# Grouping the attention scores and the state-space outputs by half instead of alternating the halves

## What was changed

Both kinds of step issue the same matmuls on the same data in another order. In Y, all twelve matmuls of g2 = 0 come before those of g2 = 1, and the three of one group follow each other; the semaphore y_ready rises after each half, and ScalarE's copy of a bank waits for that bank's half alone. In S, all four matmuls of head 0 come before those of head 1; s_ready rises after each head, VectorE's bias of a head waits for that head alone, and a head of the next step waits only until its own bank was read.

```diff
@@ -1352,40 +1352,31 @@
             pe.wait_ge(state_done, b + 1)
             for g2 in range(2):
                 round_free("Y", b, g2)
-            for jj in range(4):
-                j = 4 * b + jj
-
-                def out_and_rows(g2):
-                    return bank[round_bank("Y", b, g2)][:, jj * P:(jj + 1) * P], slice(g2 * NS, (g2 + 1) * NS)
-
-                for g2 in range(2):
-                    o, r = out_and_rows(g2)
-                    nc.tensor.matmul(o, Mt[:, 2 * j + g2, :], u8[:, 2 * j + g2, :], start=True, stop=False)
-                for g2 in range(2):
-                    o, r = out_and_rows(g2)
+                for jj in range(4):
+                    j = 4 * b + jj
+                    g = 2 * j + g2
+                    r = slice(g2 * NS, (g2 + 1) * NS)
+                    o = bank[round_bank("Y", b, g2)][:, jj * P:(jj + 1) * P]
+                    nc.tensor.matmul(o, Mt[:, g, :], u8[:, g, :], start=True, stop=False)
                     nc.tensor.matmul(o, CL[r, 0, j, GH:], tr[r, j, :], start=False, stop=False)
-                for g2 in range(2):
-                    o, r = out_and_rows(g2)
                     last = nc.tensor.matmul(o, CL[r, 1, j, GH:], ti[r, j, :], start=False, stop=True)
-                    if jj == 3:
-                        last.then_inc(y_ready, 1)
+                last.then_inc(y_ready, 1)
 
         def scores(m):
 
-            if m:
-                pe.wait_ge(s_biased, 2 * m)
-            else:
-                pe.wait_ge(proj_taken, 2 * N_IN)
-            for nn in range(2):
-                n = 2 * m + nn
-                for a in range(2):
-                    for kv in range(NKV):
-                        r = slice(kv * HD, (kv + 1) * HD)
+            for kv in range(NKV):
+                if m:
+                    pe.wait_ge(s_biased, 2 * m + kv - 1)
+                else:
+                    pe.wait_ge(proj_taken, 2 * N_IN)
+                r = slice(kv * HD, (kv + 1) * HD)
+                for nn in range(2):
+                    n = 2 * m + nn
+                    for a in range(2):
                         o = bank[kv][:, (2 * nn + a) * P:(2 * nn + a + 1) * P]
                         last = nc.tensor.matmul(o, qT[r, n, 2 * a:2 * a + 2, :].rearrange("p g q -> p (g q)"),
                                                 kTp[r, n * CHUNK:n * CHUNK + P], start=True, stop=True)
-                        if nn == a == 1:
-                            last.then_inc(s_ready, 1)
+                last.then_inc(s_ready, 1)
 
         def transposes_p(m):
             pe.wait_ge(p_done, m + 1)
@@ -1863,7 +1854,7 @@
         def y_out(b):
 
             for g2 in range(2):
-                act.wait_ge(y_ready, 2 * b + 2)
+                act.wait_ge(y_ready, 2 * b + g2 + 1)
                 dst = u8[:, :, :].rearrange("p (j g) c -> p g j c", g=2)[:, g2, 4 * b:4 * b + 4, :]
                 act.activation(dst, bank[round_bank("Y", b, g2)][:, :].rearrange("p (j c) -> p j c", j=4),
                                ACT.Copy).then_inc(y_taken, 1)
@@ -2524,7 +2515,7 @@
             if m >= 2:
                 dve.wait_ge(pt_ready, 2 * m - 2)
             for kv in range(NKV):
-                dve.wait_ge(s_ready, 2 * m + 2)
+                dve.wait_ge(s_ready, 2 * m + kv + 1)
                 dve.scalar_tensor_tensor(sco[m % 2][:, kv, :, :, :].rearrange("p n a k -> p n (a k)"),
                                          bank[kv][:, :].rearrange("p (n k) -> p n k", n=2), HD ** -0.5,
                                          biast[:, kv, :].unsqueeze(1).to_broadcast([P, 2, 256]),
```

## What the kernel has to compute

```python
x = x + 0.5 * swiglu(rms_norm(x, ff1_norm), ff1_w_gate, ff1_w_up, ff1_w_down)
proj = rms_norm(x, mix_norm) @ w_in                  # q | k | v | u
...
scores = einsum('bnqkgd,bnskd->bkgnqs', q, k_win) * HEAD_DIM ** -0.5 - slopes * dist
m = maximum(max(scores), sink)
p = exp(scores - m)
p = p / (sum(p) + exp(sink - m))
attn = einsum('bkgnqs,bnskd->bnqkgd', p, v_win)
...
states = associative_scan(lam_bar, u @ b_bar)        # 32 groups x 64 complex states
y = real(einsum('blgp,ghp->blgh', states, c)) + d_skip * u
ssm = gelu(y) * sigmoid(gelu(y) @ w_glu + b_glu)
...
x = x + concat(rms_norm(attn), rms_norm(ssm)) @ w_out
x = x + 0.5 * swiglu(rms_norm(x, ff2_norm), ff2_w_gate, ff2_w_up, ff2_w_down)
```

## The kernel as it stood

| what | value |
|---|---|
| time, median of 3 runs | 1693.03 us (1692.54 to 1699.73) |
| profiled execution, its own time | 1692.54 us |
| span of its profile | 1690.9 us |
| mean granted TensorE clock | 0.979 of full speed |
| busy PE / DVE / ACT / POOL | 1623.1 / 1095.7 / 721.8 / 549.6 us |
| HBM traffic over the span | 131 GB/s |

### One profiled run, no edit

How to read it: one execution, slowest core, us unless ns; L and a number is a source line. 1 busy time by engine, 2 the same in 40 slices (tenths; PEclk the granted TensorE clock), 3 DMA queues, 4 the chain that set the end, 5 groups by cost and what they waited for, 6 DMA issues and landing times.

```text
span 1690.9 us, 21907 instructions
## 1 busy us (share of the span) xinstructions
PE 1623.1 (96%) x7540; PEld 1334.6 (79%) x7540; DVE 1095.7 (65%) x1697; ACT 721.8 (43%) x1319; POOL 549.6 (33%) x968
## 2 busy tenths in 40 slices
PE   6999999999999999999688799999999999999998
PEld 5778888888888887887566688788888888888887
DVE  5966667766678868313774447856566656677765
ACT  6544343333444445314375334543333343444452
POOL 4004888778767875100443332000000000000011
PEclk9999999999999999999889799999999999999998
DMA  6345344333696443425841035223322332785443
GB/s 212 121 99 104 113 137 154 117 113 134 212 353 191 135 108 106 159 54 92 115 100 50 14 100 174 75 77 135 114 100 100 118 131 94 259 296 164 122 111 119
DMA packets 156246, 223.23 MB, mean 132 GB/s; under 512 B 17904, under 2 KB 96368, under 8 KB 152944
## 3 DMA queue, kind: packets, MB, share of 16 engines
q1 hardware_dynamic: 153072, 214.27, 41.0%
q0 software_dynamic: 3072, 7.62, 2.4%
HBM read 151.90 MB, written 69.96 MB: 131 GB/s over the span
## 4 chain that ended last, share of the span: by engine, by line
PE 84%; DVE 6%; DMA 3%; ACT 2%; issue 2%; POOL 2%; SPq 1%; POOLq 0%; DVEq 0%; ACTq 0%
PE bank L1059 27%; PE bank L1060 27%; PE bank L1061 27%; DVE hblo L2128 1%; DMA Mt<-k_scratch 1%; DVE ws_lo L2092 1%; POOL ssq L2648 1%; DMA ebs<-eb_scratch 1%; PE bank L1082 1%; PE bank L1494 0%; DMA x_in<-in_x_dram 0%; PE bank L1363 0%; DVE htmp L2039 0%; SPq L1018 0%; POOL ssq_y L3012 0%
## 5 line engine op out<-in xcount | busy, mean ns | idle before, releaser
L1059 PE MATMUL bank<-hbhi,ws_lo 128*128 128x512 f32 x1056 | 413.8, 392 | 10.8 <-DVE ws_lo L2092 4.9
L1060 PE MATMUL bank<-hblo,ws_hi 128*128 128x512 f32 x1056 | 411.6, 390 | 0.0
L1061 PE MATMUL bank<-hbhi,ws_hi 128*128 128x512 f32 x1056 | 411.5, 390 | 0.0
L2648 POOL TENSOR_TENSOR ssq<-ssq,sqt 128x512 f32<-128x512 f32 x31 | 46.6, 1502 | 697.6 <-ACT sqt L1540 695.3
L1059 PEld LDWEIGHTS bank<-hbhi,ws_lo 128*128 128x128 f32 x1056 | 198.7, 188 | 57.2 <-issue 7.9
L1059 PE MATMUL bank<-d_hi,ws_lo 128*128 128x512 f32 x616 | 240.6, 391 | 0.0
L1061 PE MATMUL bank<-d_hi,ws_hi 128*128 128x512 f32 x616 | 239.7, 389 | 0.0
L1060 PE MATMUL bank<-d_lo,ws_hi 128*128 128x512 f32 x616 | 239.6, 389 | 0.0
L1061 PEld LDWEIGHTS bank<-hbhi,ws_hi 128*128 128x128 f32 x1056 | 198.7, 188 | 41.4
L1060 PEld LDWEIGHTS bank<-hblo,ws_hi 128*128 128x128 f32 x1056 | 198.7, 188 | 41.2 <-issue 0.5
L1608 ACT ACTIVATE loc<-bank 128x512 f32<-128x512 f32 x160 | 95.6, 597 | 254.9 <-PE bank L1061 254.9
(11 more groups left out here) (282 smaller groups left out, 2639.1 us busy)
## 6 DMA issues: line engine op xcount, KB each, us to landing
b_scratch<-loc SPq DMA_DIRECT2D x42, 1024.0 KB, 7.2
d_in<-b_scratch SPq DMA_DIRECT2D x154, 256.0 KB, 3.1
raw2a<-in_ff_w_up_dram SPq DMA_DIRECT2D x44, 512.0 KB, 4.8
loc<-in_ff_w_gate_dram SPq DMA_DIRECT2D x36, 512.0 KB, 4.5
x_scratch<-xT SPq DMA_DIRECT2D x4, 2048.0 KB, 10.8
dw_lo_place<-in_ff_w_down_dram SPq DMA_DIRECT2D x8, 1024.0 KB, 7.6
xT<-x_scratch SPq DMA_DIRECT2D x8, 1024.0 KB, 7.0
x_in<-in_x_dram SPq DMA_DIRECT2D x8, 512.0 KB, 6.7
```

The source lines that it names most:

```text
L1059: nc.tensor.matmul(o, wl, rh, start=first, stop=False, skip_group_check=chain)
L1060: nc.tensor.matmul(o, wh, rl, start=False, stop=False, skip_group_check=chain)
L1061: return nc.tensor.matmul(o, wh, rh, start=False, stop=last, skip_group_check=chain)
L2648: pool.tensor_tensor(ssq_of(norm, h), ssq_of(norm, h), sqt_of(norm, a), ALU.add).then_inc(ssq_done, 1)
```

## Forecast, written ahead of the run

No single engine was taken as the bound, but a chain of waits through TensorE, ScalarE, VectorE and short DMA trips. About 10 us added, less what is given back, net about 6, gave 1699 us, range 1692.5 to 1705.

## Timing with the edit

The edit cost 0.82% of the run time.

The changed kernel takes 1709.09 us (median of 18 runs, 1705.74 to 1711.22) against 1693.95 us of the kernel before (18 runs, 1691.31 to 1706.36): a ratio of 1.0082, 95% interval 1.0073 to 1.0092. That is 0.8% slower, about 14 us by the ratio and 15 by the medians. The profiled execution took 1708.03 us, its span 1706.3 us.

A forecast was written before the change was run, and what follows sets the result against it.

The forecast's parts named there:

- TensorE's neighbours on different halves overlap, and grouping takes that away: In score and output steps: alternating records cost 0.07 us each, same-half ones 0.12; grouping puts every 64-row matmul behind a same-half one.
- The prediction's rival: On TensorE: if pitch depended on something other than row halves, earlier releases alone would give 1690 us; faster had chance 0.04.
- An output step of twelve records a pair costs 0.12 to 0.14 us a record, twice that at half clock: In the output steps: block 0 was to grow by about 3 us, blocks 1 and 2 by about 1.5 each.
- the streak that gave 0.14: In TensorE's timeline: eight 128-row transposes took 1.09 us, 0.14 each, used as the upper price of a record.
- Block 3 has no term in the sum: In the output steps: the prediction gave growth for blocks 0, 1 and 2 only, and none for block 3.
- About 3.5 us come back from earlier copies, an overlapped bias step and slack: Copy waits: 0.81 us at block 2, about 0.6 behind block 0; half of VectorE's 1.30; slack before block 1, 1.5.
- Score steps 2, 6 and 7 add 1.5, 1.5 and 0.8 us: In the score steps: 2 and 6, estimated at the lower clock, grow 1.5 us each, step 7 by 0.8.
- Net: about 6 us: For the whole kernel: about 10 us added, less what is given back, leaves about 6 us slower, 0.35%.
- The prediction's way to a larger loss: Same-half records cost as much as 128-row ones; block 0 also delays injections and recurrence: 1704 us; slower had chance 0.34.
- the term for blocks 0 to 2: In the output steps: growth of about 3 us for block 0 and about 1.5 each for blocks 1 and 2.
- the direction: For the whole kernel: slower by about 6 us, 0.35%, short of half a per cent.

## Afterwards

### Why the prediction was wrong

The main cause of the 0.8% is the order of the matmuls in the four SSM output steps, called blocks 0 to 3 here. A pair of groups (two 128-row and four 64-row matmuls) takes 2.11 us at full clock instead of 1.29. About 0.4 us of the growth is the lost overlap of 64-row matmuls on the two row halves (partitions 0 to 63 and 64 to 127), and about 0.4 us is two more changes between 128-row and 64-row matmuls, 0.2 us each. With the output steps regrouped alone the kernel took 1.0071 times the time of before (1.0052 to 1.0090), with the scores regrouped alone 0.9982 times (0.9962 to 1.0001).

1. *TensorE's neighbours on different halves overlap, and grouping takes that away.* Right. With the halves alternating the weight loads of both halves start at the same instant; on one half each matmul waits 0.21 us for the one ahead. The Trainium skill, "TensorE: Matmul & The Clock Gate", Part 3, section "The mechanism", says that weight loads overlap matmuls in flight when their row groups differ; the trace agrees with it, 0.22 us for two such matmuls against 0.42. The prediction's rival, that pitch depends on something other than the halves, was right in part: it depends on the changes too, and that made the kernel slower, not faster.

2. *An output step of twelve records a pair costs 0.12 to 0.14 us a record, twice that at half clock; block 0 grows by 3 us, blocks 1 and 2 by 1.5 each.* This is the step that failed. Pricing every record alike, from streaks of one shape, left out what it costs to go from one shape to the other. Block 0 grew from 9.1 to 15.1 us, by 6.0, and blocks 1, 2 and 3 from 5.1 to 8.5, by 3.35 each.

   With the halves alternating again but the changes kept at four a pair, a pair took 1.68 us at full clock and 2.91 at half clock, between 1.29 and 2.11 and between 2.31 and 3.76. So the lost overlap is 0.43 us a pair and 0.85 at half clock, 1.7 and 3.4 us a block, near what the sum had; the two added changes are another 0.39 and 0.60, 1.6 and 2.4 us a block, and had no term. The price of a record was a little high (about 0.11 us at full clock here, as a matmul of two records takes 0.22), partly as the streak that gave 0.14, eight records of transposes, itself held a change: 1.03 us up to the 64-row scores behind it (869.39 less 868.36), of which eight records at half of 0.215 us make 0.86.

   The trace of the kernel before had the price already: its two 128-row matmuls took 0.64 us up to the change behind them (weight loads at 865.79 and 866.43 us), where two matmuls of one kind on one half take 0.42. With the halves still grouped but the 128-row matmuls of a bank put first, so that the changes fall from 16 to 4 a step, a step took 6.13 us and the kernel 1.0019 times the time of before (0.9998 to 1.0041). The Trainium skill, "TensorEngine Tiling (Array Packing)", section "Key Properties", has it as a rule that changing the tiling mode, and not just the tile, drains TensorE; the trace agrees in so far as each change costs 0.2 us at full clock, and doesn't show a drain as such.

3. *Block 3 has no term in the sum.* This failed too. Before the change block 3 was off the chain, but once the steps had grown, TensorE itself became the chain from the first output matmul to the last (841.23 to 892.72 us), with block 3 in it. That alone is 3.35 us, of which about 1.0 came back behind it.

4. *About 3.5 us come back from earlier copies, an overlapped bias step and slack.* Some 2.2 us of it came back on TensorE: the wait of 0.81 us for a copy ahead of block 2 and of 1.36 us for VectorE ahead of block 1 were both gone. The bias of the last score step did overlap, and ended 0.9 us behind the step's matmuls instead of 1.5 (884.08 less 883.17, and 871.98 less 870.48), but the chain by then went through block 3 on TensorE.

5. *Score steps 2, 6 and 7 add 1.5, 1.5 and 0.8 us.* Too much: the last step grew from 1.09 to 1.64 us at full clock, as nothing but overlap is lost where every matmul has 64 rows. Step 2 even shrank, from 2.01 to 1.64 us (796.63 less 794.62, and 796.50 less 794.86): the granted clock at 795 to 797 us was 1.00 there instead of 0.50. In the one profiled execution of each kernel it was 1.00 in all four with grouped scores, whatever the order of the output steps, and 0.50 in both with alternating scores; why stays open. The sum was too high here by 2 us or more, which hid, by luck, part of the miss in the output steps.

6. *Net: about 6 us.* From the first output matmul to the end of block 3, TensorE's timeline gives +6.0 for block 0, +0.8 for the four steps behind it, 3 x 3.35 for the other blocks, +0.55 for the last score step and -2.2 for the waits that went: 15.2 us, against 15.1 measured (51.4 less 36.35, from 841.23 to 892.64 us and from 840.29 to 876.64). From there to the start of the last weighted sum it takes 10.05 us instead of 11.10, so that the whole stretch grows by 14.0 (61.46 less 47.45), about as much as the kernel. Block 0's end holds three records of the score step behind it. Of the 0.8 behind block 0, part goes with the clock: at 856 to 860 us it was 0.50 in the changed kernel and 1.00 in the kernel before. What set the later rise stays open; the kernels with only a part of the change, or with other orders, had it between 856 and 860 us. The prediction's way to a larger loss, 1704 us, had records on one half as dear as 128-row ones and nothing absorbed. The first held (0.21 to 0.22 us a matmul of either kind), 2.2 us were absorbed, and the price of the changes and block 3 carried the time past it.

So the direction and the first mechanism were right, but the term for blocks 0 to 2 was 6 us where they grew by 12.7, as the changes between 128 and 64 rows had no price, block 3 was missing, and the range ended 4 us short.

### What to carry to other kernels

Price a stream of small matmuls by its seams as well as its records: count the places where the number of contracted rows goes from 128 to 64 or back, and the places where a 64-row matmul stands behind one on the same half. Here a seam cost as much as a whole f32 matmul of 128 columns (0.2 us), and an alternating neighbour was worth half of one. A streak used as a price should be one without such a seam at its end. A wait taken off the other engines (2.2 us here) doesn't pay for a stream that is 16 us longer and becomes the chain itself.

### What the runs showed of the hardware that was not expected

- A change between 128-row and 64-row matmuls costs 0.2 us of TensorE at full clock, in either direction; the next weight load starts 0.42 us after the one ahead of it instead of 0.21. At the half clock it costs 0.3 us (0.72 against 0.43 us for the first and the second 64-row matmul of a group).
- Two f32 matmuls on different row halves take 0.22 us together, as long as one on its own, also with a 128-row matmul on either side of the two; their weight loads started at the same instant.
